# Late modulation tiles of layer 1 split between VectorE and TensorE; a third gated product started inside the state-space loop

**Profile.** One profiled execution on the slowest core, in us unless ns is written; L12 is line 12 of the kernel. 1 busy time (PEld: TensorE's weight loads), 2 busy tenths in 40 slices (PEclk: granted clock), 3 DMA queues, 4 the chain that ended last, 5 costly groups with the idle time before them and its releaser, 6 DMA issues.

```text
span 875.2 us, 12777 instructions
## 1 busy us (share of the span) xinstructions
PE 804.0 (92%) x5191; PEld 449.3 (51%) x5192; DVE 326.0 (37%) x740; ACT 189.6 (22%) x315; POOL 183.1 (21%) x285
## 2 busy tenths in 40 slices
PE   3899979999999999999679999769999999989894
PEld 1367634565465565554555554434444756535441
DVE  1437994461131131311599711342000313214224
ACT  2402330351231221311700110421001203101112
POOL 2518679029400000000123200040011112101000
PEclk9999999999999999999979999869999999999998
DMA  9999999949999999994997792502788799999992
GB/s 322 347 357 387 382 369 342 345 158 422 420 421 422 422 423 422 422 420 204 363 372 264 259 382 97 192 17 100 294 318 304 274 422 417 419 420 420 418 401 76
DMA packets 72263, 289.66 MB, mean 331 GB/s; under 512 B 9302, under 2 KB 10614, under 8 KB 47384
## 3 DMA queue, kind: packets, MB, share of 16 engines
q1 hardware_dynamic: 66784, 279.98, 82.0%
q0 software_dynamic: 4736, 7.35, 2.5%
q10 hardware_dynamic: 696, 1.68, 0.5%
HBM read 281.64 MB, written 13.63 MB: 337 GB/s over the span
## 4 chain that ended last, share of the span: by engine, by line
PE 80%; DMA 9%; DVE 7%; SPq 2%; ACT 1%; issue 1%; DVEq 0%; ACTq 0%
PE PS L1876 20%; PE PS L1897 13%; PE PS L1905 7%; PE PS L2247 7%; PE PS L1879 6%; DMA ring<-in_moe_w 6%; PE PS L1929 4%; PE PS L1834 3%; PE PS L1608 3%; PE PS L1638 3%; DMA ring<-in_ab_w_in 2%; PE PS L1700 2%; PE PS L2232 2%; PE PS L1717 2%; SPq L392 2%; PE PS L2210 1%
## 5 line engine op out<-in xcount | busy, mean ns | idle before, releaser
L1897 PE MATMUL PS<-ring,work 128*64 128x512 f32 (+1 forms) x512 | 129.3, 595 | 2.6 <-DMA ring<-in_moe_w 2.5
L1876 PE MATMUL PS<-ring,hT 128*64 128x256 f32 x896 | 109.2, 386 | 7.4 <-DMA ring<-in_moe_w 7.4
L1876 PE MATMUL PS<-ring,yg 128*64 128x256 f32 x896 | 106.2, 379 | 0.0
L1425 DVE TENSOR_TENSOR work<-work,PS 128x512 f32<-128x512 f32 x32 | 22.0, 688 | 208.2 <-PE PS L1876 158.8
L1876 PEld LDWEIGHTS PS<-ring,hT 128*64 128x64 f32 x896 | 62.7, 138 | 49.1 <-issue 11.8
L1897 PEld LDWEIGHTS PS<-ring,work 128*64 128x64 f32 (+1 forms) x512 | 42.8, 143 | 76.0 <-issue 69.5
L1876 PEld LDWEIGHTS PS<-ring,yg 128*64 128x64 f32 x896 | 64.5, 137 | 32.6 <-issue 0.4
L1905 PE MATMUL PS<-work,xhat 128*128 128x256 f32 (+1 forms) x256 | 66.0, 417 | 4.0 <-issue 4.0
L682 POOL DMA_INDIRECT y_rows<-yg,row_no x24 | 23.4, 974 | 188.4 <-DVE yg L1433 164.9
L1905 PEld LDWEIGHTS PS<-work,xhat 128*128 128x128 f32 x256 | 48.9, 193 | 24.3 <-issue 18.3
L2247 PE MATMUL PS<-ring,yg 128*128 128x512 f32 x128 | 59.4, 615 | 0.0
(11 more groups left out here) (410 smaller groups left out, 1025.7 us busy)
## 6 DMA issues: line engine op xcount, KB each, us to landing
ring<-in_moe_w SPq DMA_DIRECT2D x96, 2048.0 KB, 16.0
ring<-in_ada_w SPq DMA_DIRECT2D x20, 2048.0 KB, 16.1
work<-in_ada_w SPq DMA_DIRECT2D x4, 2048.0 KB, 14.0
ring<-in_s_glu_w SPq DMA_DIRECT2D x4, 2048.0 KB, 11.8
ring<-in_ab_w_in SPq DMA_DIRECT2D x3, 2048.0 KB, 22.1
ring<-in_ab_w_out SPq DMA_DIRECT2D x2, 2048.0 KB, 15.4
ring<-rot_tables SPq DMA_DIRECT2D x2, 2048.0 KB, 11.2
rot_tables<-grow POOLq DMA_DIRECT2D x8, 256.0 KB, 5.6
```

The source lines that it names most:

```text
L1425: v.tensor_tensor(pairs_out(he[:, e % 2, :]), pairs_out(he[:, e % 2, :]), pairs(bank[e % 2 * 2 + 1 if direct else 1]), ALU.mult).then_inc( ...
L1876: last = mm(dst[64 * u:64 * u + 64, 0:256], hg[k][:, e * P:e * P + 64], w[:, k, 256 * u:256 * u + 256], start=k == 0, stop=k == KD - 1)
L1897: last = mm(dst, left[:, at:at + (64 if narrow else P)], w[:, c4, h * HALF:(h + 1) * HALF], start=c4 == 0, stop=c4 == KF - 1)
```

**Timings so far.**

- time, median of 3: 879.59 us
- the profiled execution's own time: 876.96 us
- its span: 875.2 us
- TensorE (PE) busy: 804.0 us, 92% of the span
- VectorE (DVE) busy: 326.0 us, 37%
- ScalarE (ACT), GpSimd (POOL) busy: 189.6 us, 183.1 us
- chain that ended last: PE 80%, DMA 9%, DVE 7%

**Reference program.**

```python
cond = jax.nn.silu(c)
for layer in range(DEPTH):                                   # 2
    mod = cond @ ada_w[layer] + ada_b[layer]
    sh_m, sc_m, g_m, sh_f, sc_f, g_f = jnp.split(mod, 6, axis=-1)
    h = _modulate(_rmsnorm(x, norm_mix_g[layer]), sh_m, sc_m)
    ...                       # layer 0: attention and LRU; layer 1: m = _s5_mixer(h, ...)
    x = x + g_m[:, None, :] * m
    h = _modulate(_rmsnorm(x, norm_ffn_g[layer]), sh_f, sc_f)
    x = x + g_f[:, None, :] * _hier_moe(h, ...)              # 16 experts
...
def _s5_mixer(...):
    ...                       # bu = u @ B; complex scan over the sequence; y = Re(h @ C) + d * u
    act = jax.nn.gelu(y.reshape(B, S, D_MODEL)).astype(h.dtype)
    zg = act @ glu_w + glu_b                                 # 1024 x 2048
    return zg[..., :D_MODEL] * jax.nn.sigmoid(zg[..., D_MODEL:])
```

**Patch.** Modulation tiles 16 and 17 are done by TensorE ahead of the loop (their loads, and those of gated tiles 0 and 1, are sent ahead of the rotation tables). Tiles 18 to 21 are no longer products of TensorE: `fold`, on VectorE, multiplies each of a tile's eight 128 x 512 blocks by its per-partition condition and adds them up, behind the loop; TensorE then sums the partitions of the four results (`fold_rows`) and transposes them. Tiles 22 and 23 are done by TensorE where it waited for the normed new rows, in place of the one keep-busy product. The first half of gated pair 1 goes into steps 4 to 7 of the loop (it stood at the last step and behind it), and the gate row of the mixer ahead of the last output. In the second feed-forward part the gate row moves behind the router.

```diff
+ADA_FOLD = 18
+ADA_LAST = 22
 ADA_ALL = 24
...
-        GLU_BANK = ((6, 5), (0, 1), (7, 4), (2, 3))
+        GLU_BANK = ((6, 5), (7, 0), (1, 4), (5, 3))
...
+                    for j in range(2):
+                        free_slot(ADA_BASE + j)
+                        send_ada(ADA_EARLY + j)
+                    for jj, q in enumerate((0, 2)):
+                        send(GLU_BASE + jj, glu[:, :, q * HALF:(q + 1) * HALF], HALF, HALF)
                     sp_.wait_ge(S("y_ps"), 16)
...
-                    for u in range(ADA_EARLY, ADA_ALL):
+                    for u in range(ADA_FOLD, ADA_FOLD + 2):
                         send_ada(u)
...
                     for jj, q in ((2, 1), (3, 3)):
                         sp_.wait_ge(S("q_ready"), KD // 2 if jj == 2 else KD)
                         send(GLU_BASE + jj, glu[:, :, q * HALF:(q + 1) * HALF], HALF, HALF)
+                    for u in range(ADA_FOLD + 2, ADA_ALL):
+                        send_ada(u)
...
+            def fold(u):
+
+                w, k_of = ada_unit(u), lambda k: condc[:, k:k + 1]
+                dve.wait_ge(S(f"ada_slot_{ADA_SLOT[u]}"), ada_turn(u))
+                link(v.tensor_scalar(w[:, 0, :], w[:, 0, :], k_of(0), None, ALU.mult))
+                for k in range(1, KD - 1):
+                    link(v.scalar_tensor_tensor(w[:, 0, :], w[:, k, :], k_of(k), w[:, 0, :], ALU.mult, ALU.add))
+                v.scalar_tensor_tensor(folded[u - ADA_FOLD], w[:, KD - 1, :], k_of(KD - 1), w[:, 0, :], ALU.mult,
+                                       ALU.add).then_inc(S("ada_used"), 1)
 
             for m, (h, b) in enumerate(GLU_PAIRS):
+                if m < 2:
+                    fold(ADA_FOLD + 2 * m)
+                    fold(ADA_FOLD + 2 * m + 1)
+                if m == 3:
+                    mod_evac(3)
+                    mod_scale(3)
                 dve.wait_ge(S("glu_sig"), m + 1)
...
+            def fold_rows():
+
+                pe.wait_ge(S("ada_used"), ADA_LAST)
+                for r in range(ADA_LAST - ADA_FOLD):
+                    for j in range(4):
+                        last = mm(bank[2][32 * j:32 * j + 32, 0:P], onez[:, 32 - r:64 - r], folded[r][:, j::4],
+                                  start=r == 0, stop=r == ADA_LAST - ADA_FOLD - 1)
                 last.then_inc(S("ada_cols_ps"), 1)
...
             def ffn(L):
...
-                keep_busy(6, 1)
+                if L == 0:
+                    keep_busy(6, 1)
+                else:
+                    ada(ADA_LAST, ADA_ALL)
                 turn_x(n)
...
-                gate_row(n)
+                if L == 0:
+                    gate_row(n)
+                else:
+                    ada_cols(4)
                 pe.wait_ge(S("strips_out"), L + 1)
...
                 last.then_inc(S("router_ps"), 1)
+                if L == 1:
+                    gate_row(n)
...
             pe.wait_ge(S("h0_ready"), 1)
             states(0)
+            ada(ADA_EARLY, ADA_EARLY + 1)
             states(1)
+            ada(ADA_EARLY + 1, ADA_FOLD)
             for k in range(KD):
                 if k + 2 < KD:
                     states(k + 2)
-                ada(ADA_EARLY + k, ADA_EARLY + k + 1)
+                if k == 1:
+                    ada_cols(2)
...
+                if k == 4:
+                    pe.wait_ge(S("mod_cols"), 3)
+                    glu_bias(1, 0, 2)
+                if k >= 4:
+                    glu_blocks(1, 0, 2 * k - 8, min(2 * k - 6, KD - 1))
                 if k == KD - 1:
                     pe.wait_ge(S("s_used"), KD)
-                    glu_bias(1, 0, 0)
                     glu_bias(1, 1, 1)
-                    glu_blocks(1, 0, 0, 3)
+                    gate_row(2)
                 outputs(k)
-            glu_blocks(1, 0, 3, KD - 1)
-            ada_cols(2)
...
-            gate_row(2)
             for m in range(1, 4):
                 if m == 2:
                     pe.wait_ge(S("grow_ready"), 3)
+                    pe.wait_ge(S("glu_sig"), 1)
...
                 for part in range(1 if m == 1 else 0, 2):
+                    if (m, part) == (3, 0):
+                        fold_rows()
+                    if (m, part) == (3, 1):
+                        ada_cols(3)
                     glu_blocks(m, part, 0, KD)
```

More of the change, by code:

```diff
@@ L295, in build @@
         diagD = w3(o, 2, P); o += 2 * P
+        onez = w3(o, 64); o += 64
         assert o <= T0, o
@@ L309, in build @@
         GLU_PAIRS = ((0, 0), (0, 1), (1, 0), (1, 1))
-        GLU_BANK = ((6, 5), (0, 1), (7, 4), (2, 3))
-        BATCHES = ((0, ADA_FIRST), (ADA_FIRST, ADA_EARLY), (ADA_EARLY, ADA_ALL))
-        arows = (arow0, arow0, arow1)
+        GLU_BANK = ((6, 5), (7, 0), (1, 4), (5, 3))
+        folded = [prods[:, m, :] for m in range(4)]
+        BATCHES = ((0, ADA_FIRST), (ADA_FIRST, ADA_EARLY), (ADA_EARLY, ADA_FOLD), (ADA_FOLD, ADA_LAST),
+                   (ADA_LAST, ADA_ALL))
+        arows = (arow0, arow0, arow1, yg[:, 0, 0:P], arow1)
+        ada_col_bank = [bank[n_] for n_ in (6, 7, 7, 2, 4)]
         def halves(tab):
@@ L465, in _ @@
                         sp_.dma_start(rot[:, 4 * h:4 * h + 4], rot_d[:, 4 * h:4 * h + 4]).then_inc(S(f"rot_in{h}"), 16)
-                    for u in range(ADA_EARLY, ADA_ALL):
+                    for u in range(ADA_FOLD, ADA_FOLD + 2):
                         send_ada(u)
-                        if u == ADA_EARLY + 1:
-                            for jj, q in enumerate((0, 2)):
-                                send(GLU_BASE + jj, glu[:, :, q * HALF:(q + 1) * HALF], HALF, HALF)
                     for jj, q in ((2, 1), (3, 3)):
@@ L636, in _ @@
             pool.sem_inc(S("h0_ready"), 1)
+            ch.link(g.memset(onez, 0.0))
+            ch.link(g.memset(onez[:, 32:33], 1.0))
             pool.wait_ge(S("x_new"), 2)
@@ L779, in rows_out @@
             def rows_out(i):
+                if i == 3:
+                    act.wait_ge(S("ada_cols_ps"), 4)
+                    s.activation(arows[i], bank[2][:, 0:P], ACT.Copy).then_inc(S("ada_rows"), 1)
+                    return
                 act.wait_ge(S("ada_used"), BATCHES[i][1])
@@ L890, in ffn @@
                 modulate(n)
-                gate_row(n)
+                if L == 1:
+                    rows_out(4)
+                else:
+                    gate_row(n)
                 act.wait_ge(S("lg_ready"), L + 1)
@@ L1010, in _ @@
             for k in range(KD):
+                if k == KD - 1:
+                    gate_row(2)
                 act.wait_ge(S("y5_ps"), k + 1)
@@ L1016, in _ @@
                     diagonal(k + 2)
-                if k == KD - 2:
+                if k == 0:
                     rows_out(2)
             for m, (h, b) in enumerate(GLU_PAIRS):
+                if m == 3:
+                    rows_out(3)
                 act.wait_ge(S("glu_ps"), 2 * m + 2)
                 s.activation(q_a[:, m, :], bank[GLU_BANK[m][1]], ACT.Sigmoid).then_inc(S("glu_sig"), 1)
-                if m == 0:
-                    gate_row(2)
             ffn(1)
@@ L1090, in mod_evac @@
                 lo, hi = BATCHES[i]
-                dve.wait_ge(S("ada_cols_ps"), i + 1)
-                if i:
+                dve.wait_ge(S("ada_cols_ps"), (1, 2, 3, 5, 6)[i])
+                if i == 3:
+                    m4 = by_c(mod4[:, 1, :, :].rearrange("p s k -> p (s k)"))
+                    by_strip = bank[2][:, P:2 * P].rearrange("p (c r) -> p c r", r=32)
+                    v.tensor_tensor(m4, by_strip[:, :, 0:4], m4, ALU.add).then_inc(S("mod_cols"), 1)
+                    dve.wait_ge(S("mod_cols"), 4)
+                    return
+                if i == 1:
                     dve.wait_ge(S("cols_ready"), 2)
@@ L1095, in mod_evac @@
                     v.tensor_tensor(m4, bank[7][:, P:P + 16].rearrange("p (c m) -> p c m", c=4), m4, ALU.add)
-                src = bank[6 if i == 0 else 7][:, 0:4 * (hi - lo)]
+                src = ada_col_bank[i][:, 0:4 * (hi - lo)]
                 units = lambda ap: ap.rearrange("p (u c) -> p u c", c=4)
@@ L1323, in ffn @@
                 prio_b = lambda n_: prio.unsqueeze(1).to_broadcast([P, n_, EPG])
+                if L == 1:
+                    mod_evac(4)
                 dve.wait_ge(S("router_ps"), L + 1)
@@ L1588, in _ @@
                 turned(k)
-            mod_evac(2)
-            mod_scale(3)
-            for m, (h, b) in enumerate(GLU_PAIRS):
+                if k == 2:
+                    mod_evac(2)
+            def fold(u):
[6 more added lines that the diff above has]
+                                       ALU.add).then_inc(S("ada_used"), 1)
+            for m, (h, b) in enumerate(GLU_PAIRS):
+                if m < 2:
+                    fold(ADA_FOLD + 2 * m)
+                    fold(ADA_FOLD + 2 * m + 1)
+                if m == 3:
+                    mod_evac(3)
+                    mod_scale(3)
                 dve.wait_ge(S("glu_sig"), m + 1)
@@ L1644, in ada_cols @@
```

(12 more changed lines are left out.)

**Forecast.** VectorE was taken to bound the loop and TensorE alone the tail behind it. A gain of 8 to 9 us there, less 1.5 to 5 us for two modulation tiles, left near 5 us: 874.6 us, range 870.0 to 879.0.

**Outcome.** The edit saved 0.62% of the run time.

The changed kernel takes 872.66 us (median of 10 runs, 868.93 to 877.64) against 878.59 us (10 runs) of the kernel before: a ratio of 0.9938, 95% interval 0.9922 to 0.9955, about 5.4 us.

The account below looks back on a forecast made before the run.

Parts of the forecast that it names:

- The loop ends with VectorE, whatever is taken from TensorE: In the loop: VectorE, busy about 9.7 us of each 10, is the limit; taking TensorE's modulation tiles does not end it sooner.
- Behind the loop TensorE alone is the limit, and 8 to 9 us go away there: Behind the loop: only TensorE limits, until 553.95 us; with work removed it ends near 544.5 to 546.5, gaining 8 to 9 us.
- The folds are ready about when TensorE asks: Beside TensorE's tail: 32 fold operations of about 0.7 us, 23 us, done near 527 us; TensorE asks at 529.
- The forecast's way to a slower kernel: Tiles 20 and 21 load late, TensorE waits some 8 us for the last fold, its clock falls: about 881 us; slower 0.11.
- Two tiles in the wait cost 1.5 to 5 us: In place of the 2.07 us keep-busy product: two modulation tiles take 3.5 to 7 us, giving back 1.5 to 5.
- The gate row behind the router saves about what the new small products cost: In the second feed-forward part: moving the gate row behind the router about offsets the new small products; no size given.
- eight transposes: In the old kernel at the keep-busy product's place: eight transposes took 3.34 us, read as TensorE at half clock.
- The experts' loads start 60 us later, but are used from 592 us on: Experts' first six tiles: loads start about 60 us later, near 560, need some 30 us, and are used from 592 on.

**Why the prediction was right, and where a step of it failed.**

The forecast was 874.6 us, a net gain near 5 us; measured were 872.66 us against 878.59, a ratio of 0.9938 (0.9922 to 0.9955). Below, the tail is TensorE's work between the end of the state-space loop and the last gated product; the last pick is VectorE's last step of the routing, which chooses each expert's rows; the gap is the time from there to TensorE's first product for the experts, which gathers those rows.

**The main cause.** From the loop's first states to the last gated product the kernel takes 8.1 us less (112.2 instead of 120.3 us), all of it behind the loop, which is as long as before, and it takes both halves of the change: the folds on VectorE make room on TensorE in the loop, and the first half of gated pair 1 and the mixer's gate row move into that room. With the folds kept and these moves undone the kernel took 877.53 us, 0.9997 of the kernel before (0.9984 to 1.001); with tiles 18 to 21 given back to TensorE in the loop and the moves kept (pair 1's half two steps later) it took 877.52 us, 0.9996 (0.9976 to 1.0017). Neither half alone made the kernel faster, both gave 0.9938. In the traces of these two, the last gated product comes 2.2 and 2.9 us sooner after the loop's first states than in the kernel before; the gap, which became longer in both (6.21 and 5.64 us, 3.10 before), and in the second a loop that starts 1.6 us later take that back.

**"The loop ends with VectorE, whatever is taken from TensorE": right.** VectorE is busy 9.6 to 9.9 us of each 10 from 450 to 490 us in the changed kernel, and ends 67.9 us after the first states, 67.8 before, 67.9 with the moves undone. In the kernel before TensorE stood 2.5 us behind VectorE at the loop's end; with the change it is 1.2 us.

**"Behind the loop TensorE alone is the limit, and 8 to 9 us go away there": right, 8.1 us.** The parts, from the chains of waits: TensorE's lag at the loop's end 1.3 us; out of the tail four blocks of the gated unit (3.5 us), the columns' small products (0.79 + 1.86 us) and the gate row (1.78 us); three blocks behind those small products that took 4.38 us, where the granted clock was 0.83 of full speed in the 10 us around them and 0.61 over them alone, and would take 2.6 at the pace of the other blocks (1.8 us). Into the tail come the sums over the folds' rows (1.94 us, forecast 1 to 3), a transpose (0.1 us) and a wait of 0.45 us for the last GELU. The sum is 8.5 us; the 43 blocks left in the tail took 37.6 us instead of the forecast 37.2, which leaves 8.1.

The tail's end at 546.07 us lies within the stated 544.5 to 546.5, but by luck. The forecast's own terms (a start at 504.2, 37.2 us of blocks, 1.1 us of biases, 1 to 3 us of row sums) add up to 543.5 to 545.5, 1 us less than it states. The tail started 1.1 us late, at 505.3: when VectorE was done the gate row still ran for 0.5 us, and two small products of the last output (0.7 us) stood behind it.

**"The folds are ready about when TensorE asks": right, with 1 us to spare.** They were sized at 23 us in all, and took 4 x 5.9 = 23.6; the last ended at 529.0 us (forecast 527), and TensorE came to it at 530.0 (forecast 529). The forecast's way to a slower kernel, late loads of tiles 20 and 21, cost VectorE 0.17 and 1.08 us of waiting and TensorE nothing.

**"Two tiles in the wait cost 1.5 to 5 us": right, 2.05 us. "The gate row behind the router saves about what the new small products cost": too small, the two together saved 1.9 us, and that cancels the tiles.** In a single run with the keep-busy product put back and the two tiles left out, the stretch from the new rows of x to VectorE's last pick fell from 18.5 to 16.4 us, so the tiles cost 2.05 us. They are 3.3 us longer than the product they replace (5.34 against 2.08 us), but the transposes behind them run in 1.97 us at a granted clock of 1.00 instead of 3.67 us at 0.50. (The forecast read its half clock from "eight transposes" in 3.34 us; they were sixteen, at 0.21 us each against 0.12 with the change, so the reading of the clock holds.) Without the tiles that stretch is still 1.93 us shorter than in the kernel before. That is what the gate row's new place is worth together with the small column products: the row's 1.98 us are replaced by 0.98 us of column products ahead of the router, and the four rank products that follow VectorE's chain take 1.30 instead of 2.33 us. Their granted clock was 1.00, after TensorE had been idle for 1.6 us, and 0.50 in the kernel before, after 3.5 us; the length of the idle time is not the whole reason, because in one other program they took 1.95 us, at a clock of 0.61, after the same 1.6 us. Net of the two: 0.1 us (18.5 against 18.4 us), where the forecast had 1.5 to 5 given back.

**"The experts' loads start 60 us later, but are used from 592 us on": the step that failed.** It asked only whether the weights come in time; they did: the loads were sent from 554.0 us on instead of 502.0, and their first product starts at 591.8. What it missed is that the loads now fill the DMA engines while TensorE stands at the branch into the experts' group. The gap was 3.10 us and became 5.44 us: 2.3 us given back. The cause was tried both ways. With the loads delayed in the kernel before, and nothing else changed, the gap became 5.32 us and the kernel 1.0041 times as long (1.0025 to 1.0057). With the loads held in the changed kernel until the first gather had begun, the gap was 2.97 us; the time was 869.4 us, 0.9912 of the kernel before (0.9892 to 0.9932) against 0.9938 (0.9922 to 0.9955) without the hold, and as these intervals overlap the gap is the surer evidence.

The wait is in the branch itself: in these four programs the branch ahead of the gather took 3.70 us (before), 6.00 (changed), 5.91 (loads delayed) and 3.57 (loads held), and the read of the flag ahead of it 0.30 to 0.31 us in each. While it runs, the trace has one 16 KB packet of instructions on the DMA engines. In all eight traces of this case the packet ends 1.51 to 1.53 us before the branch does and takes 0.9 to 1.1 us; what differs is when it begins, 0.9 and 1.3 us after the branch with the DMA engines empty, 3.4 to 4.3 us after it with them full of weights. So the branch follows the packet, and the packet comes late when weights are moving; what holds it up there was not tried by itself. The Trainium skill, "Runtime: NRT & Kernel Launch", section "Instruction fetch mechanics", says that a taken branch out of the window already fetched forces a DMA fetch of the target page before execution goes on; the gap behind the branch agrees with it, 3.0 to 3.1 us with the DMA engines empty and 5.3 to 6.2 us with them full.

So the forecast's net gain came out nearly right, but in part by luck: of what it expected to lose to the two tiles, 0.1 us was lost there, and 2.3 us went to the branch's gap, which it had not counted. In the two traces: 8.1 us less to the last gated product, 0.1 us more to the last pick, 2.3 us more in the gap, and from there to the end 1.1 us less, which no experiment followed (294.4 us against 295.4; the eight traces lie between 294.2 and 296.3); the loop starts 0.2 us later. The sum is the 6.5 us by which the spans differ.

**What to carry to other kernels.**

Where two engines share a loop and a tail, work taken off the one that does not set the loop's pace does not end the loop sooner; the room pays when work from the tail moves into it. Cost the two steps together, not one by one. When loads move, ask not only whether they arrive in time, but what else uses the DMA engines while they run, an engine's instructions behind a branch among it. Work put into a wait in place of a shorter filler costs what it outlasts the filler by, less what a faster clock gives back behind it: two tiles of 5.3 us in place of a 2.1 us filler cost 2 us.

**What the runs showed of the hardware.**

- The gap behind TensorE's branch into a group whose code comes later depends on what the DMA engines do: 3.10 and 2.97 us with them empty, 5.32, 5.44, 5.64, 5.79, 5.95 and 6.21 us in six programs with them full of weights.
- That branch took 3.57 and 3.70 us with the DMA engines empty and 5.9 to 6.8 us with them full; the same instruction took 0.06 to 0.09 us the other seven times that each program ran it. In all eight programs it ended 1.51 to 1.53 us after a 16 KB instruction packet.
- VectorE's folds ran beside TensorE's tail without slowing it: the first 11 blocks took 9.71 us beside the folds and 9.71 us in the program without folds, and the next 16 took 13.93/16 = 0.87 us each beside them, against 27.68/32 = 0.865 us in the kernel before.
